# Source rows of each weight chunk stored in transposed blocks of sixteen by eight

### What does this kernel compute?

```python
h = x @ w_in[l]
a_q, a_k, a_v, b_q, b_kv, b_g, m_q, merge = jnp.split(h, split_at, axis=-1)
o_a = diff_attention(a_q, a_k, a_v, ...)
o_b = nsa_attention(b_q, b_kv, b_g, ...)
o_m = memory_attention(m_q, mem, w_mem_kv[l])
up = jnp.einsum('btnc,ncd->btnd', jnp.stack([o_a, o_b, o_m], axis=2), w_branch[l])
y = jnp.sum(sigmoid(merge) * up, axis=2) @ w_out[l]
x = layer_norm(ALPHA * x + y, ln1_g[l], ln1_b[l])
# peer_ffn: scores of 8 heads, top 16 picks, then
hid = gelu(einsum('cd,chkd->chk', xc, u_tab[ec]))
out = einsum('chk,chkd->cd', gc * hid, v_tab[ec])
x = layer_norm(ALPHA * x + out, ln2_g[l], ln2_b[l])
```

### What was edited?

The stream tensor gets the shape 176 x 16 x 8 x 2304. The row for partition p = 16 a + b (a from 0 to 7, b from 0 to 15) is stored at place 8 b + a of its chunk. The load names the source as [a, b, w], so that each partition receives the same 2048 numbers as before: partitions p and p + 1 read rows that lie eight places apart, partitions p and p + 16 read rows that lie side by side. The destination, the number of bytes, the waits and all instructions of the other engines are untouched.

```diff
@@ -339,7 +339,7 @@
                 if n >= RING:
 
                     sp.wait_ge(s_used, n - RING + 1)
-                sp.dma_start(ring[n % RING], stream[n, :, 0:HW]).then_inc(s_ring[n % RING], 16)
+                sp.dma_start(ring[n % RING], stream[n, :, :, 0:HW].rearrange("b a w -> a b w")).then_inc(s_ring[n % RING], 16)
             sp.wait_ge(s_norm, 2)
             sp.dma_start(out, final).then_inc(s_out, 16)
             sp.wait_ge(s_out, 16)
@@ -1249,9 +1249,9 @@
-    stream = np.zeros((SLOTS, P, PITCH), np.float32)
+    stream = np.zeros((SLOTS, 16, 8, PITCH), np.float32)
     for n, (name, i) in enumerate(STREAM):
-        stream[n, :, 0:HW] = parts[name][i]
+        stream[n, :, :, 0:HW] = parts[name][i].reshape(8, 16, HW).transpose(1, 0, 2)
```

### Where does the old version spend its time?

One profiled execution on the slowest core, in us unless ns is written; L12 is line 12 of the kernel. 1 busy time (PEld: TensorE's weight loads), 2 busy tenths in 40 slices (PEclk: granted clock), 3 DMA queues, 4 the chain that ended last, 5 costly groups with the idle time before them and its releaser, 6 DMA issues.

```text
span 781.8 us, 6265 instructions; the slowest of 8 cores (778.6 to 781.8 us)
## 1 busy us (share of the span) xinstructions
PE 523.2 (67%) x2737; PEld 181.9 (23%) x2737; DVE 146.5 (19%) x279; ACT 57.9 (7%) x121; POOL 99.7 (13%) x72
## 2 busy tenths in 40 slices
PE   0589899989997989978898678566531000256565
PEld 0134333323333523324344021002210000000000
DVE  0000001000101061102020000000407999700001
ACT  0001201001020020012013000001001000000000
POOL 0000000000000000000000000000232888732100
PEclk9999999999999999989899565556655555565555
DMA  8999999999999999999999999999999999999993
GB/s 261 343 337 337 338 345 340 358 334 342 338 342 333 340 342 341 333 334 332 342 344 342 324 341 343 341 342 334 334 340 345 336 342 334 338 342 341 333 331 133
DMA packets 36809, 259.35 MB, mean 332 GB/s; under 512 B 4356, under 2 KB 5162, under 8 KB 5546
## 3 DMA queue, kind: packets, MB, share of 16 engines
q1 hardware_dynamic: 25920, 187.44, 70.5%
q0 software_dynamic: 9216, 67.11, 25.2%
q10 hardware_dynamic: 1646, 4.40, 1.7%
HBM read 257.89 MB, written 0.26 MB: 330 GB/s over the span
## 4 chain that ended last, share of the span: by engine, by line
DMA 69%; PE 20%; POOL 6%; DVE 2%; issue 2%; ACT 1%; SPq 0%; POOLq 0%
DMA raw_ring<-in_stream 55%; DMA raw_ring<-in_v_tab,work 15%; PE ps L588 12%; POOL raw_ring L365 4%; PE ps L566 3%; POOL main L365 2%; PE ps L724 1%; PE ps L937 1%; PE ps L760 1%; PE ps L672 1%; ACT main L379 1%; PE ps L877 0%; PE ps L575 0%; PE ps L925 0%; PE ps L618 0%
## 5 line engine op out<-in xcount | busy, mean ns | idle before, releaser
L588 PE MATMUL ps<-raw_ring,work 128*128 128x512 f32 x448 | 213.6, 633 | 22.6 <-DMA raw_ring<-in_stream 22.4
L566 PE MATMUL ps<-raw_ring,main 128*32 128x512 f32 x832 | 131.7, 733 | 42.1 <-DMA raw_ring<-in_stream 40.8
L937 PE MATMUL ps<-raw_ring,main 128*32 128x512 f32 x208 | 47.8, 1016 | 118.9 <-DVE main L1204 89.9
L588 PEld LDWEIGHTS ps<-raw_ring,work 128*128 128x128 f32 x448 | 88.2, 202 | 145.7 <-issue 117.4
L365 POOL DMA_INDIRECT main<-in_u_tab,work x9 | 16.6, 1849 | 575.5 <-DVE work L1162 559.3
L379 ACT ACTIVATE main<-ps 128x512 f32<-128x512 f32 (+7 forms) x61 | 28.7, 500 | 395.3 <-PE ps L588 117.9
L1200 DVE CUSTOM_DVE_ANT_0 main<-raw_ring,main 128x2048 f32<-128x2048 f32 x23 | 52.7, 2293 | 3.3
L566 PEld LDWEIGHTS ps<-raw_ring,main 128*32 128x32 f32 x832 | 21.1, 118 | 127.6 <-DMA raw_ring<-in_stream 86.9
L937 PEld LDWEIGHTS ps<-raw_ring,main 128*32 128x32 f32 x208 | 5.3, 138 | 160.2 <-DVE main L1204 90.3
L925 PE MATMUL ps<-raw_ring,main 128*32 128x256 f32 x256 | 25.8, 553 | 24.8 <-DMA raw_ring<-in_stream 19.5
L365 POOL DMA_INDIRECT raw_ring<-in_v_tab,work x26 | 36.9, 1421 | 32.9 <-PE ps L937 29.5
(11 more groups left out here) (171 smaller groups left out, 237.9 us busy)
## 6 DMA issues: line engine op xcount, KB each, us to landing
raw_ring<-in_stream SPq DMA_DIRECT2D x176, 1024.0 KB, 30.4
work<-in_x_t SPq DMA_DIRECT2D x2, 1024.0 KB, 9.7
main<-in_mem_t ACTq DMA_DIRECT2D x1, 2048.0 KB, 20.2
main<-in_keys_t ACTq DMA_DIRECT2D x1, 1024.0 KB
main<-main ACTq DMA_DIRECT2D x24, 32.0 KB, 8.7
main<-in_packed SPq DMA_DIRECT2D x1, 503.0 KB, 19.6
raw_ring<-in_v_tab,work POOLq DMA_INDIRECT x26, 40.3
main<-in_gates ACTq DMA_DIRECT2D x1, 384.0 KB, 11.9
```

The costliest lines, as they stand in the source:

```text
L566: last = pe.matmul(ps[ROWS * j:ROWS * (j + 1), bank, :], rows_t, w[:, BAND * j:BAND * (j + 1)], start=first, stop=final)
L588: last = pe.matmul(ps[:, 2 + t, :], x_of[:, 4 * (i % 4) + c, t * P:(t + 1) * P], w[:, c, :], start=i % 4 + c == 0, stop=i % 4 == 3 and c == 3)
L937: last = pe.matmul(ps[ROWS * j:ROWS * (j + 1), 0, :], spread[:, m, :], nest[g % NEST][:, BAND * j:BAND * (j + 1)], start=m == 0, stop=m == ...
```

### How long did it take before?

| | |
|---|---|
| time, median of 3 runs | 782.31 us (780.62 to 782.45) |
| the profiled execution | 783.62 us |
| its span, slowest core | 781.8 us (cores: 778.6 to 781.8) |
| TensorE matmul busy | 523.2 us, 67% |
| VectorE / GpSimd / ScalarE busy | 146.5 / 99.7 / 57.9 us |
| moved by DMA | 259.35 MB, mean 332 GB/s |
| stream loads | 176, issue to landing 30.4 us in the median |

### What happened to the run time?

Run time went up by 46.8%.

The changed kernel takes 1147.42 us (median of 4 runs, 1143.29 to 1151.35) against 781.51 us (780.62 to 782.45) in the same comparison: ratio 1.468, 95% interval 1.465 to 1.471. It is 366 us slower, inside the forecast range and 51 us above the point of 1096.

What follows compares the result with a forecast made beforehand. The prediction took the kernel to be bound by DMA transfers where the change acts: 191 MB at 213 GB/s take 897 us, the stream ends near 899, plus 197 us behind it gives 1096 us, range 1040 to 1310.

Steps and rivals of the forecast that it cites:

- the kernel is bound by transfers, so a slower stream lengthens it: Stream stretch, 100 to 585 us: DMA engines 99 to 100 percent busy at 338 to 343 GB/s, 55 percent of span.
- TensorE only waits longer: TensorE during the stream: the slower stream only lengthens its waits; no size given.
- eight engines move 213 GB/s: Stream loads: with 8 outermost blocks only 8 of 16 DMA engines take part, expected to move 213 GB/s.
- the bounds of 170 and 220 GB/s: Eight engines' rate: 170 at today's sustained rate per engine (1323 us), at most about 220 from short slices (1067 us).
- the stream ends near 899 us: End of the stream: 191 MB at 213 GB/s take 897 us, so it ends near 899 instead of 585.
- half of 6 MB of gathered rows: Before the stream's end: the eight engines also carry half of some 6 MB of expert rows gathered by then.
- the 197 us behind the stream (782 - 585) stay: Behind the stream: gathered expert rows from another queue and the final normalisation, 197 us, unchanged.
- The alternative named for the other side: Stream loads: 128 rows still spread over 16 engines, 340 GB/s, about 781 us or some less; within 0.3 percent 0.13, faster 0.07.

### Why was the prediction right, and where it was short?

**Main cause: the stream loads ran on 8 of the 16 DMA engines.** The changed kernel named each load's source with 8 blocks outermost. In its stream stretch the DMA share fell from 0.99 to 0.52 and the rate from 338 to 213 GB/s. With the rows back in their old order but still 8 blocks outermost the kernel took 1143.61 us, as much as the changed kernel's 1147.42 within 0.4%; with 4 blocks 2008.68 us, at a share of 0.25 and 106 GB/s. The Trainium skill, "DMA: Bandwidth & Descriptors", section "Why a DMA increments its semaphore by 16 and not by 1", states that a transfer uses the largest number of engines up to 16 that divides the slowest dimension of both sides; the shares of 0.52 and 0.25 agree. So do the packets: 8 fewer for each load with 8 blocks, 12 fewer with 4, none fewer with 16.

**The step "the kernel is bound by transfers, so a slower stream lengthens it": right.** TensorE's wait for stream chunks on its two main lines rose from 63 us (22.4 + 40.8) to 276 us (74.7 + 200.9). Before, and then after:

```profile
L588 PE MATMUL ps<-raw_ring,work 128*128 128x512 f32 x448 | 213.6, 633 | 22.6 <-DMA raw_ring<-in_stream 22.4
L566 PE MATMUL ps<-raw_ring,main 128*32 128x512 f32 x832 | 131.7, 733 | 42.1 <-DMA raw_ring<-in_stream 40.8
```

```profile
L588 PE MATMUL ps<-raw_ring,work 128*128 128x512 f32 x448 | 246.2, 712 | 74.7 <-DMA raw_ring<-in_stream 74.7
L566 PE MATMUL ps<-raw_ring,main 128*32 128x512 f32 x832 | 155.8, 839 | 202.1 <-DMA raw_ring<-in_stream 200.9
```

"TensorE only waits longer" was not exact: its matmuls also took longer, 596 us busy in all instead of 523, at a lower granted clock (mean of the slowest core 0.772 to 0.697). It did not set the time: from 60 to 900 us it was busy for 513 of 840 us, while the share of the DMA engines stood at 0.52, all that eight can give.

**The step "eight engines move 213 GB/s": right for the long middle, 213 GB/s from 60 to 900 us.** The prediction worked out only the bounds of 170 and 220 GB/s and took 213 between them without a working, so that the exact hit is partly luck. The trace has the reason: the median packet of 8 KiB took 309 ns before as after, 26.5 GB/s for one engine and 212 for eight. The forecast range also left out the price of its own lower bound: 170 GB/s gave 1323 us, the range ended at 1310.

**The step "the stream ends near 899 us": 59 us too early.** It ended at 958.5 us. Three pieces show in the trace:

- The start. From 20 to 60 us the eight engines moved 125 and 154 GB/s at the same busy share. Some 5.7 MB of stream had come by 60 us (8.34 MB in the queue less 2.6 MB of other inputs), where 58 us at 213 GB/s, less half of 5.1 MB of early inputs, gives 9.8: 4.1 MB, or 19 us. With 4 blocks outermost this start was hardly there (97 GB/s from 20 to 40 us, then 106).
- The middle. From 60 to 900 us the loads' queue moved 175.6 MB, where 840 us at 213 GB/s, less half of 3.4 MB of other transfers, gives 177.2: 1.6 MB, or 8 us.
- The end. From 900 to 960 us the stream moved only 3.24 MB, 15 us of work at 213 GB/s, while 12.16 MB of expert rows came by the other queue over the same engines. The last chunk's matmuls ended at 958.5 us: 43 us lost. The prediction had allowed 14 of them, half of 6 MB of gathered rows. More than 13 MB came before the stream's end, and half of that is 31 us. As many gathers had been issued by then as before (13), but the stream lasted 68 us behind the first of them instead of 26. The other 12 us fit the packets of both queues, which took 435 to 440 ns in the mean here instead of 312.

**The step "the 197 us behind the stream (782 - 585) stay": nearly.** They became 1141.5 - 958.5 = 183 us, 14 less; that more expert rows had come already would do this, but no run shows it alone. The start, the middle and the end beyond what was allowed are 19 + 8 + 29 = 56 of the 59 us. With the 14 less behind the stream the profiled span lies 46 us over the forecast, and the median time 51.

**The alternative named for the other side was wrong as a price.** It said that the rows of a load in blocks would still be spread over all 16 engines, only in another order, and that the kernel would then take 781 us. With 16 blocks outermost all 16 engines were busy, but the kernel took 963 to 988 us with the rows in order and 980 to 1003 us scattered. A load in blocks costs some 180 to 220 us on this kernel even with every engine in it, and this cost stood nowhere in the prediction. In the changed kernel it shows at the start only: from 60 us on its packets took 309 ns. The scattering itself costs little: rows eight places apart in the plain two-dimensional load took 782.77 us against 778.99 (ratio 1.0044).

**What stays open.** Why 16 engines move as little as 233 GB/s with a load in blocks. The Trainium skill, "SBUF — State Buffer", section "Door 1: The DMA port swizzle", states that within each half of the 128 partitions those 32 apart are written through the same port, and "DMA: Bandwidth & Descriptors", section "The descriptor swizzle", that a plain 128-partition transfer gives each engine one port of its own. If a load in blocks gives engine e the partitions 8e to 8e + 7 instead, engines 0 to 3 meet engines 4 to 7 at the same ports, and 8 to 11 meet 12 to 15, while they run in step, and they part as they drift. The starts at 234 to 258 GB/s and the climb to 332 and 338 on some cores would fit that, and so would the climb from 125 to 213 GB/s with 8 engines; but a kernel meant to crowd them further, with two loads of 64 partitions for a chunk, was not slower (895 and 977 us). All of this is argued. No run here shows which engine writes which partition. A load in 16 blocks whose engines stay apart by partition wasn't tried.

### What carries over to other kernels?

Look at the outermost dimension of a load's source before anything else: 128 rows as one dimension gave 338 GB/s, 16 blocks 233 to 332, 8 blocks 213, 4 blocks 106. If rows must be scattered in memory, scatter them with one uniform step, as the interleaving of eight chunks does at 0.4% cost, and not with nested blocks. And a DMA share that falls over an unchanged byte count is the sign of idle engines, as 0.52 and 0.25 were here, while a full share at a low rate (1.02 at 233 GB/s) means that each engine is slowed.

### What was not expected of the hardware?

- An engine moves more when fewer work: 26.6 GB/s with 8 and 26.5 with 4, against 21 with 16 at 340 GB/s. Halving the engines so took 37% of the rate and not 50%. The usual packet is no faster: from 200 to 400 us the median packet of 8 KiB took 309 ns in the plain load (16 engines) and with 8 and 4 engines. In the plain load 22% took over 400 ns, with 8 under 1%.
- The packet count of the queue told here how many engines a load uses: 25920 packets with 16, 24512 with 8, 23808 with 4, one small packet less in each of 176 loads for each engine left out.
- With 16 blocks outermost, cores of one chip with the same program differed by 177 us (808.8 to 986.1; in the execution of 962.52 us by 77), though the cores of the kernel before differ by 3.2.
- The issue of a load on SyncE's queue can take as long as the transfer of a chunk: 4.6 us in the median with 8 engines, 9.5 us with 4, 0.33 us before.
